# Mixer of a diffusion block: input tiles a tile ahead, quarter gate products, split convolution, one-function gelu, pooling on VectorE

## The edit

The order of the tiles and of every engine's work in the mixer is new: each x tile comes a tile ahead of its g tile. The gate products use 64x64 quarters of TensorE: each head's weights of both gates lie in a tile `gw` without zeros, and four products (two gates, two heads) write two banks; two of them read U, the others `usw`, a copy of U with its two halves of partitions swapped, which GpSimd's DMA queue makes. Convolution and swap go in three parts of the tokens. The gelu is one ScalarE function at the taking of g. Pooling's operations move from GpSimd to VectorE. The units of the projection use three PSUM banks (`zbank`) in place of four. Left out below are renamed indices, the loads' order of the modulation, and the body of the pooling.

```diff
-        COLT = [("p", 0), ("p", 1), ("x", 0), ("g", 0), ("x", 1), ("g", 1), ("x", 2), ("g", 2), ("x", 3), ("g", 3),
+        COLT = [("p", 0), ("p", 1), ("x", 0), ("x", 1), ("g", 0), ("x", 2), ("g", 1), ("x", 3), ("g", 2), ("g", 3),
...
-        GUNITS = [(i, d, g, q) for i in range(NI) for d in range(2) for g in (1, 0) for q in range(3)]
+        GUNITS = [(i, d, q) for i in range(NI) for d in range(2) for q in range(3)]
+        zbank = lambda u: bank[u if u < 4 else u % 3]
...
-                        sp.dma_start(bdg[64 * h:64 * h + 64, 2 * d + g, :, 64 * h:64 * h + 64],
+                        sp.dma_start(gw[64 * g:64 * g + 64, d, :, 64 * h:64 * h + 64],
...
-            sp.wait_ge(s_pd, 2)
+            spread_row(3)
+            sp.wait_ge(s_rm, 6)
+            sp.wait_ge(s_g, len(GUNITS))
             sp.dma_start(gff[:], everywhere(norm_ffn_g[0:1])).then_inc(s_scin, 16)
-            spread_row(3)
...
-            def add(o_, a_, b_):
-                return pool.tensor_tensor(o_, a_, b_, ALU.add)
-
-
-            for m in range(2):
...
-                pool.tensor_tensor(z4, C0[:, :, 0:COLS].rearrange("p (t r) c -> p t r c", r=2), z4,
-                                   ALU.subtract).then_inc(s_pd, 1)
+            for i in range(NI):
+                for q, (a, w) in enumerate(GPARTS):
+                    pool.wait_ge(s_conv, 3 * i + q + 1)
+                    if i:
+                        pool.wait_ge(s_g, GUNITS.index((i - 1, 1, q)) + 1)
+                    for h in range(2):
+                        pool.dma_start(usw[64 * h:64 * h + 64, a:a + w], U[i % 2][64 - 64 * h:128 - 64 * h, a:a + w])\
+                            .then_inc(s_usw[q], 16)
...
-                        pe.wait_ge(s_zu, u - 3)
+                        pe.wait_ge(s_zu, u - 2)
...
-            def gates(i, d):
+            def gates(i, d, q):
+
+                a, w = GPARTS[q]
+                n = GUNITS.index((i, d, q))
                 if d == 0:
-                    pe.wait_ge(s_conv, i + 1)
-                for g in (1, 0):
-                    for q, (a, w) in enumerate(GPARTS):
-                        n = GUNITS.index((i, d, g, q))
-                        if n >= 3:
-                            pe.wait_ge(s_gu, n - 2)
-                        pe.matmul(bank[4 + n % 3][:, 0:w], bdg[:, 2 * d + g, i, :], U[i % 2][:, a:a + w],
-                                  start=True, stop=True).then_inc(s_g, 1)
+                    pe.wait_ge(s_conv, 3 * i + q + 1)
+                    pe.wait_ge(s_usw[q], 32 * (i + 1))
+                if n >= 2:
+                    pe.wait_ge(s_gu, 2 * n - 2)
+                b_a, b_x = bank[3 + 2 * (n % 2)], bank[4 + 2 * (n % 2)]
+                lo, hi = slice(0, 64), slice(64, P)
+                pe.matmul(b_a[lo, 0:w], gw[lo, d, i, lo], U[i % 2][lo, a:a + w], start=True, stop=True)
+                pe.matmul(b_x[hi, 0:w], gw[hi, d, i, hi], U[i % 2][hi, a:a + w], start=True, stop=True)
+                pe.matmul(b_a[hi, 0:w], gw[lo, d, i, hi], usw[lo, a:a + w], start=True, stop=True)
+                pe.matmul(b_x[lo, 0:w], gw[hi, d, i, lo], usw[hi, a:a + w], start=True, stop=True).then_inc(s_g, 1)
...
+            gates(0, 0, 0)
+            gates(0, 0, 1)
+            z_unit(4, 0, range(0, 1))
+            gates(0, 0, 2)
+            z_unit(4, 0, range(1, 2))
+            gates(0, 1, 0)
+            gates(0, 1, 1)
+            z_unit(4, 0, range(2, 5))
+            late_mod(8)
+            late_mod(9)
+            gates(0, 1, 2)
+            z_unit(4, 0, range(5, KD))
+            late_mod(10)
+            z_unit(4, 1, range(0, 4))
+            late_mod(11)
+            z_unit(4, 1, range(4, KD))
+            late_mod(12)
+            late_mod(13)
+            gates(1, 0, 0)
+            gates(1, 0, 1)
+            z_unit(5, "c", range(0, 3))
+            gates(1, 0, 2)
+            z_unit(5, "c", range(3, 6))
+            gates(1, 1, 0)
+            gates(1, 1, 1)
+            z_unit(5, "c", range(6, KD))
+            z_unit(5, 0, range(0, 5))
+            gates(1, 1, 2)
+            z_unit(5, 0, range(5, KD))
+            late_mod(14)
+            late_mod(15)
+            z_unit(5, 1)
+            z_tile(6)
+            gates(2, 0, 0)
+            gates(2, 0, 1)
+            z_unit(7, "c", range(0, 4))
+            gates(2, 0, 2)
+            z_unit(7, "c", range(4, KD))
+            gates(2, 1, 0)
+            gates(2, 1, 1)
+            z_unit(7, 0, range(0, 6))
+            gates(2, 1, 2)
+            z_unit(7, 0, range(6, KD))
+            z_unit(7, 1)
+            z_tile(8)
...
             def take_g(i, parts):
                 if i >= 2:
                     act.wait_ge(s_y, 3 * (i - 1))
-                if i >= 1:
-                    act.wait_ge(s_gel, i)
                 for part in parts:
                     u = UNIT[(("g", i), part)]
                     act.wait_ge(s_z, u + 1)
-                    A_(gz[i % 2][:, part * HALF:(part + 1) * HALF], bank[u % 4][:], ACT.Copy)
-                    A_(gt[:, part * HALF:(part + 1) * HALF], bank[u % 4][:], ACT.Square).then_inc(s_zu, 1)
-
-            def gelu_tanh(i):
-                act.wait_ge(s_gp, i + 1)
-                A_(gt[:], gt[:], ACT.Tanh, scale=GELU_C).then_inc(s_gth, 1)
+                    A_(gz[i % 2][:, part * HALF:(part + 1) * HALF], zbank(u)[:],
+                       ACT.Gelu_apprx_tanh).then_inc(s_zu, 1)
...
+            for what, a in HIS[0:6]:
+                early_hi_part(what, a)
             take_x(0, ("c", 0))
             mod_row(0)
             take_x(0, (1,))
-            take_g(0, (0,))
+            take_x(1, ("c", 0, 1))
             mod_row(1)
-            take_g(0, (1,))
-            rec_gates(0)
-            gelu_tanh(0)
-            for what, a in SPLIT[0:7]:
+            rec_gates(0, (0, 1))
+            rec_root(0)
+            mod_row(2)
+            early_hi_part("z", 6)
+            take_g(0, (0, 1))
+            rec_gates(1, (0,))
+            take_x(2, ("c",))
+            rec_gates(1, (1,))
+            take_x(2, (0,))
+            rec_root(1)
+            mod_row(3)
+            for what, a in HIS[7:11]:
                 early_hi_part(what, a)
-            take_x(1, ("c",))
-            take_x(1, (0,))
-            mod_row(2)
-            rec_root(0)
-            take_x(1, (1,))
-            take_g(1, (0,))
-            mod_row(3)
-            for what, a in SPLIT[7:11]:
-                early_hi_part(what, a)
-            take_g(1, (1,))
-            rec_gates(1)
-            gelu_tanh(1)
+            take_x(2, (1,))
             early_hi_part("z", 7)
-            for i in range(2, NI):
-                take_x(i, ("c",))
-                rec_root(i - 1)
-                take_x(i, (0, 1))
-                early_hi_part("z", 2 * i + 4)
-                take_g(i, (0,))
-                early_hi_part("z", 2 * i + 5)
-                take_g(i, (1,))
-                rec_gates(i)
-                gelu_tanh(i)
-            rec_root(3)
+            early_hi_part("z", 8)
...
+            def pooled_rows(m):
+
+                z = yT[:, :, 4 + m, :]
+                r0, r1 = ((6, 25), (0, 32))[m]
+                dve.wait_ge(s_zu, UNIT[(("p", m), 1)] + 1)
...
+            pooled_rows(0)
+            pooled_columns(0)
+            pooled_rows(1)
...
             def conv(i):

                 dve.wait_ge(s_zu, UNIT[(("x", i), 1)] + 1)
-                for a, b, w in ((0, 0, CTX), (CTX, CTX + 3, SEQ)):
-                    u = U[i % 2][:, a:a + w]
+                for a, w in GPARTS:
+                    u, b = U[i % 2][:, a:a + w], a + 3 if a else 0
                     for tap in (0, 1, 3):
                         ins = stt(out=u, in0=zpad[:, b + tap:b + tap + w], scalar=V("convw", tap * NI + i), in1=u,
                                   op0=ALU.mult, op1=ALU.add)
                         if tap != 3:
                             link(ins)
-                ins.then_inc(s_conv, 1)
-
-            def gelu_poly(i):
-                dve.wait_ge(s_zu, UNIT[(("g", i), 1)] + 1)
-                link(ts(gt[:], gt[:], 0.044715, 1.0, ALU.mult, ALU.add))
-                tt(gt[:], gt[:], gz[i % 2][:], ALU.mult).then_inc(s_gp, 1)
-
-            def gelu_end(i):
-                dve.wait_ge(s_gth, i + 1)
-                stt(out=gz[i % 2][:], in0=gt[:], scalar=1.0, in1=gz[i % 2][:], op0=ALU.add,
-                    op1=ALU.mult).then_inc(s_gel, 1)
...
+            def gated(i):
+
+                dve.wait_ge(s_zu, UNIT[(("g", i), 1)] + 1)
                 dve.wait_ge(s_y, 3 * i + 2)
                 tiles = lambda a: a.rearrange("p (t n) -> p t n", n=P)
-                stt(out=yT[:, :, i, :], in0=tiles(gz[i % 2][:]), scalar=0.5, in1=tiles(RH[1][:, CTX:]), op0=ALU.mult,
-                    op1=ALU.mult).then_inc(s_y, 1)
+                tt(yT[:, :, i, :], tiles(gz[i % 2][:]), tiles(RH[1][:, CTX:]), ALU.mult).then_inc(s_y, 1)
...
-            for i in range(NI):
-                if i == 1:
```

(249 more changed lines are left out.)

86 lines of the change are left out of this document (14 added, 72 removed).

## What the kernel has to compute

```python
def rglru_direction(u, wa, ba, wx, bx, lam, h0, reverse):
    uh = u.reshape(B, N, 8, 64)                                # 8 heads of 64 channels
    r = sigmoid(einsum('bnhi,hij->bnhj', uh, wa) + ba)         # gate a
    ig = sigmoid(einsum('bnhi,hij->bnhj', uh, wx) + bx)        # gate x
    log_a = -8.0 * r * softplus(-lam)
    a = exp(log_a)
    b = sqrt(-expm1(2.0 * log_a)) * (ig * u)
    return scan(h_t = a_t * h_{t-1} + b_t, h0, reverse)

def token_mixer(h, ...):
    z = h @ w_in                                  # columns: z_x 512, z_g 512, z_p 256, z_f 256
    u = conv_centred(z_x, conv_w, conv_b)         # 4 taps along the tokens
    hf = rglru_direction(u, forward); hb = rglru_direction(u, backward)
    y_a = (hf + hb) * gelu(z_g)                   # gelu in its tanh form
    y_p = pool_branch(z_p)                        # box means over a 16 x 64 grid, then a product per 64 channels
    y_f = fourier_branch(z_f)
    return concatenate([y_a, y_p, y_f]) @ w_out

x = x + gate * token_mixer(modulate(rms_norm(x)))
x = x + gate * hier_moe(modulate(rms_norm(x)))    # top group, top 2 of 4 experts
return rms_norm(x, final_norm_g)
```

## The kernel as it stood

| | |
|---|---|
| time, median of 3 runs | 867.79 us (866.53 to 868.27) |
| profiled execution: its own time, its span | 868.4 us, 866.6 us |
| busy in the span: TensorE, VectorE, ScalarE, GpSimd | 785.4, 609.6, 438.1, 198.4 us |
| chain that ended last: TensorE, VectorE, ScalarE, DMA | 77%, 9%, 5%, 4% |
| TensorE clock granted, mean | 0.963 of full speed |

### Profiler output for the unedited kernel

The page is one execution under the profiler, slowest core; times in us unless marked ns, Lnnn a source line. Parts: engine busy times, 40 slices in busy tenths (PEclk is TensorE's granted clock), DMA queues, the critical chain, the costliest instruction groups (busy, mean ns, idle before and its releaser), DMA issues.

```text
span 866.6 us, 12146 instructions
## 1 busy us (share of the span) xinstructions
PE 785.4 (91%) x3985; PEld 587.5 (68%) x3986; DVE 609.6 (70%) x701; ACT 438.1 (51%) x544; POOL 198.4 (23%) x194
## 2 busy tenths in 40 slices
PE   2899998999999999993699999999999999999970
PEld 0455353476767787883578888888887888888850
DVE  2340587988879854566798896588865889847866
ACT  3242167597694531233246665267562577425562
POOL 2008993000000000000313142221532215411120
PEclk9999999999999999997699999999999999999995
DMA  9965735200305435345675996959959599957884
GB/s 357 365 166 174 260 125 162 82 25 25 97 1 193 172 124 217 122 146 194 242 263 188 378 375 214 350 165 377 376 194 336 189 376 376 374 168 220 269 309 195
DMA packets 85244, 193.65 MB, mean 223 GB/s; under 512 B 10708, under 2 KB 23138, under 8 KB 85214
## 3 DMA queue, kind: packets, MB, share of 16 engines
q1 hardware_dynamic: 77730, 167.51, 53.5%
q0 software_dynamic: 7120, 25.15, 11.1%
q10 hardware_dynamic: 364, 0.60, 0.2%
HBM read 169.12 MB, written 24.66 MB: 224 GB/s over the span
## 4 chain that ended last, share of the span: by engine, by line
PE 77%; DVE 9%; ACT 5%; DMA 4%; issue 2%; SPq 1%; POOLq 0%; ACTq 0%; DVEq 0%; POOL 0%
PE bank L1161 10%; PE bank L1163 10%; PE bank L1162 10%; PE bank L869 7%; PE bank L1184 5%; PE bank L1185 5%; PE bank L1183 5%; PE bank L1051 3%; PE bank L1052 3%; PE bank L1053 3%; PE bank L914 3%; PE bank L1150 2%; DMA mfirst<-in_mod_w 2%; DVE U L1724 2%; PE bank L866 2%
## 5 line engine op out<-in xcount | busy, mean ns | idle before, releaser
L1873 DVE TENSOR_TENSOR gu<-raw_gu,gu 128x2048 fp32r<-128x2048 f32 x64 | 145.1, 2287 | 26.7 <-ACT gu L1495 26.6
L1161 PE MATMUL bank<-gu,xp 128*128 128x512 f32 x368 | 147.3, 400 | 4.1 <-DVE xp L1967 3.0
L1495 ACT ACTIVATE gu<-raw_gu 128x2048 fp32r<-128x2048 f32 x64 | 122.1, 1918 | 49.2 <-PE bank L1163 39.2
L1163 PE MATMUL bank<-gu,xp 128*128 128x512 f32 x368 | 144.9, 394 | 0.0
L1162 PE MATMUL bank<-gu,xp 128*128 128x512 f32 x368 | 144.7, 393 | 0.0
L2035 DVE TENSOR_TENSOR dn<-raw_dn,dn 128x1024 fp32r<-128x1024 f32 x64 | 76.6, 1221 | 20.4 <-ACT dn L1531 19.7
L869 PE MATMUL bank<-hT,wring 128*128 128x512 f32 x192 | 88.4, 608 | 0.0
L1161 PEld LDWEIGHTS bank<-gu,xp 128*128 128x128 f32 x368 | 70.0, 190 | 19.0 <-issue 3.4
L1163 PEld LDWEIGHTS bank<-gu,xp 128*128 128x128 f32 x368 | 70.0, 190 | 15.1
L1162 PEld LDWEIGHTS bank<-gu,xp 128*128 128x128 f32 x368 | 70.2, 191 | 13.9
L1531 ACT ACTIVATE dn<-raw_dn 128x1024 fp32r<-128x1024 f32 x64 | 65.7, 1058 | 20.1 <-DMA raw_dn<-in_expert_w_down 14.0
(11 more groups left out here) (344 smaller groups left out, 1459.0 us busy)
## 6 DMA issues: line engine op xcount, KB each, us to landing
raw_gu<-in_expert_w_gate SPq DMA_DIRECT2D x64, 512.0 KB, 7.9
raw_gu<-in_expert_w_up SPq DMA_DIRECT2D x64, 512.0 KB, 9.2
raw_dn<-in_expert_w_down SPq DMA_DIRECT2D x64, 512.0 KB, 10.7
mring<-in_mod_w SPq DMA_DIRECT2D x18, 1024.0 KB, 5.6
mfirst<-in_mod_w SPq DMA_DIRECT2D x6, 1024.0 KB, 18.9
wring<-in_w_in SPq DMA_DIRECT2D x12, 512.0 KB, 3.7
xt<-in_x SPq DMA_DIRECT2D x2, 2048.0 KB, 12.7
xr<-in_x SPq DMA_DIRECT2D x8, 512.0 KB, 3.7
```

Of the source, the lines that this page charges most:

```text
L1161: pe.matmul(bank[g][:], x_hi, w_hi, start=k == 0, stop=False)
L1163: mm = pe.matmul(bank[g][:], x_lo, w_hi, start=False, stop=k == KD - 1)
L1495: A_(gu[j][0][:], raw_gu[j][:], ACT.Copy).then_inc(s_hgu, 1)
L1873: tt(gu[j][1][:], raw_gu[j][:], gu[j][0][:].bitcast(F32), ALU.subtract).then_inc(s_logu[j], 1)
```

## On the chip

Change in run time: +0.56%.

The changed kernel takes 872.45 us (median of 6 runs, 870.80 to 874.13) against 867.73 us before (6 runs): a ratio of 1.0056, 95% interval 1.0044 to 1.0068. It is slower by 4.7 us, where 846 us was forecast. The profiled execution took 872.9 us, its span is 871.1 us.

The account below looks back on a forecast made before the run. The prediction took TensorE to bound the mixer: 867.8 us less 20 (gate products) less 6.6 (old waits) plus 5 (new waits) gives 846 us, 8 times in 10 between 836 and 862.

Parts of the forecast that it names:

- TensorE bounds the mixer, VectorE has gaps: In the mixer TensorE is the bound, busy 28.91 of 30 us, then all of 20, at full clock; VectorE and ScalarE have gaps.
- Quarter products side by side halve the gate products, 20 us off: Mixer gates: four quarter products running side by side halve 40.1 us of TensorE time to about 20 us.
- The old waits go, 6.6 us off: TensorE's waits for ScalarE at the gates and the modulation row, 4.1 and 2.5 us, go, with projection steps between gate products.
- Pooling fits into VectorE's idle stretch; convolution is freed of contention: VectorE loses the gelu's steps and contention with GpSimd, and gets the pooling mostly in a stretch where it is idle.
- Six more table loads on ScalarE: ScalarE gets about six more table loads of 1.28 us, off the path as long as it has gaps.
- About 5 us of new waits: TensorE waits 5 us: VectorE makes eight low parts before the third tile's convolution; the swapped copy needs transfers after each part.
- The experts only move earlier: The expert part after the mixer only starts earlier; no separate term in the sum.

## Looking back

### Why the prediction was wrong

The forecast was 846 us; the kernel went from 867.7 to 872.4. The main cause is the order of VectorE's program. It makes the low parts of the projection's weights, 1.2 us each: those for the fourth x tile and the fourth g tile stand behind a backward scan, a sum and a gating product, that for the first Fourier tile behind the input of the last recurrence. TensorE waits 9.7 us for these three, and its clock is halved behind the gaps. With three low parts moved ahead, and nothing else but one high part, the kernel takes 860.4 us: 12 us less than the change, and 7 us less than the kernel before. The second cause is the copy of U with swapped halves, which the quarter products wait for.

- **TensorE bounds the mixer, VectorE has gaps.** Right for TensorE in the kernel before (busy for 172.6 of 180.2 us), and the reason why the change could have paid. For VectorE it was read too favourably: from 150 to 180 us it was busy for 29.19 of 30 us, more than TensorE with 28.91. After the change TensorE no longer set the pace: between 94 and 280 us TensorE stood idle for 19.5 us, before for 7.6 us in the same stage.
- **Quarter products side by side halve the gate products, 20 us off.** The mechanism was right, the term too large. A quarter covers a quarter of the array, not half; four of them side by side take the place of two full products. 36.9 us became 24.1, 12.8 us off. The 40.1 us that were to be halved added groups of two shapes, which overlap; counted once they were 36.9. And part of the quarters ran at half clock; with low parts early and no copy, at full clock, they took 21.1 us.
- **The old waits go, 6.6 us off.** Nearly so. The waits for ScalarE at the gates and at a modulation row, 4.1 and 2.5 us, became 0.9 us at the gates and 1.1 us for a load of modulation weights.
- **Pooling fits into VectorE's idle stretch; convolution is freed of contention.** Right. Between 60 and 90 us VectorE went from 2.0 to 22.6 us busy. The first tile's convolution took 18.4 us before, beside GpSimd's pooling, where the second tile's took 5.4 us with GpSimd idle; now the first tile's takes 6.0 us.
- **Six more table loads on ScalarE.** 14 instead of 8 in the mixer, 1.28 us each. No run took them away, so what they cost is not shown; with them and the three projection banks in place, the kernel with low parts early and full gate products (859.0 us) kept TensorE busy for 172.2 of 174.1 us.
- **About 5 us of new waits.** This step failed. It named one place, the third tile's convolution behind eight low parts with the copy after it, and there the gate products do wait 4.2 us, for the copy (0.2 us in a run without it). It did not follow VectorE's program further, to where the next projection tiles get their weights, and it left out the clock. Measured: 9.7 us of waits for low parts, 7.6 us for the swapped copy, and 8.0 us because products ran at a lower clock (166.3 us busy, against 158.2 for the same products in a run with low parts early and no copy). That is 25 us in place of 5; 3.0 of the 8.0 us are in the gate products and so also in their term above.
- **The experts only move earlier.** They only move, but later: they start 3.8 us later (425.8 against 422.0 us), and the rest is 0.9 us.

The clock is part of the size of the loss. In the first gap, from 179.7 us, TensorE idled for 2.2 us, worked for 1, idled for 2.0, and the granted clock fell to 0.71 and then 0.50; it was back at 1.00 by 196 us. A gate product of the same shape took 0.59 us ahead of the fall and 1.06 us after it. The Trainium skill ("TensorE: Matmul & The Clock Gate", Part 1) gives two levels, 1.2 and 2.4 GHz, the lower one after idle time; the trace agrees, with 0.50 and 1.00.

What the quarters bring depends on the order around them. With low parts late they save 10.0 us (882.4 us with full products, 872.4 with quarters); with low parts early nothing (859.0 and 860.4), because TensorE then stands 8.9 us at the gates for the copy of the swapped halves and runs at a lower clock behind that. In a run without that copy, with low parts early, the Fourier branch began 23.7 us earlier than after the change. Its gates were of other heads, so it only shows what the waits cost: taken off 872.4 us that would be about 849 us (an estimate), near the forecast. Without the copy alone, the low parts left where they were, that branch began 2.3 us later, and TensorE waited 19.4 us for low parts. Two loads of 512 KB beside the fourth tile's copy were not the reason for its delay: with them moved away the wait was 4.7 us instead of 4.9. What is the reason stays open; a load of projection weights of 512 KB still went out beside it.

### What to carry to other kernels

When a change takes work from the engine that bounds a stage, follow the other engines' programs in their order and ask for each wait of the freed engine at which step of theirs it is met; totals of busy time do not tell (VectorE was busy for only 11.7 us of the 20 us stretch in which TensorE stood idle for 7.7). Small steps that the bounding engine needs belong ahead of long ones that nobody waits for yet. And where a trace shows the granted clock fall behind such gaps, price them above their length: here products at the lower clock cost 8.0 us beside 17.3 us of waits.

### What the runs showed of the hardware

A transfer of 64 partitions within SBUF, 64 or 128 KB, took 2.2 to 7.3 us from issue to landing (median 2.6), long beside the 1.1 us of the gate products that read a part at full clock. Two idle gaps of 2.2 and 2.0 us with one microsecond of work between them went with the fall of TensorE's granted clock from 1.00 to 0.50; in the kernel before, waits of up to 1.1 us at the gates left it at 1.00 from 150 to 260 us.
